# RWKV prompt scan: transposes as quadrant products, state additions of two chunks in one pass, and a new place for W and U0

## The chip, the cores and the metric

The kernel runs on all 8 cores of one Trainium2 chip. Every core runs the same program on its own data. The metric is the device time in microseconds of the slowest core; the median of several runs is quoted. In the profile PE is TensorE (matrix products), PEld its weight loads, DVE is VectorE, ACT is ScalarE, POOL is GpSimd, SP is SyncE, which here issues the DMAs.

## What is computed

One layer of a hybrid decoder: RMSNorm, one combined projection, three groups of heads in parallel (sliding window attention, dilated attention, RWKV-7 time mixing), output projection, squared-ReLU MLP, final norm. The change touches only the RWKV-7 part of the prompt (6 heads of 64, 2048 tokens), which the reference computes token by token:

```python
def step(S, inp):
    r_t, w_t, k_t, v_t, kk_t, a_t = inp
    sa = jnp.einsum('nhij,nhj->nhi', S, -kk_t)
    S = S * w_t[:, :, None, :] + sa[..., None] * (kk_t * a_t)[:, :, None, :] + v_t[..., None] * k_t[:, :, None, :]
    return S, jnp.einsum('nhij,nhj->nhi', S, r_t)
```

Every core scans the whole prompt up to its own 256 tokens, which stand last, and keeps outputs only for those.

## The kernel before

The program is a row of stages: projection, attention of the sample, attention of the prompt, the RWKV scan of the prompt (`rwkv_prompt`), and the output projection with the MLP. The stage after the scan needs its result. The scan works in the chunked form: 8 segments of 256 tokens, each of 4 chunks of 64 tokens (NCH = 4). Heads lie in pairs on the partitions, p = 0 to 2 for the pair (NP3 = 3), h or k = 0, 1 for the half of 64 partitions; b = 0, 1 is the block of 128 tokens and c = 0, 1 the chunk in it.

All four compute engines walk the same list of events, made by `prompt_order` (L2066), each in that order, and an engine does only the part of an event that is its own. Nothing else orders the work: an engine never takes a later event before an earlier one. Semaphores (`W_`, `job`, `done`) hold each event until its inputs exist. In each iteration of the list five segments are in work: `hop` moves the state through segment s-1, `level` inverts segment s, `front` makes the products of segment s+1, `prep` its decays and vectors of segment s+2. The events:

- `A`, `B` (`gram`, L2262): products of two 64-token sides, 64x64 operands. A pair of events (both k) is issued together, its products alternate over the four 64x64 quadrants of the array: `half(k)` picks the rows, `half(c)` the columns. `A` goes through ACT (copy, L2475) and SP to DRAM, from where POOL takes the 16x16 blocks and inverts them (`inverse`, parts 0 to 4); SP brings them back for `Q` and `V1`.
- `T` i (`turn`, L2281): transposes of beta (0), kappa (1), v (2) and alpha (3) of a segment, as three transposes of 128x128 (L2286) for each block b; ACT copies each bank out (L2485).
- `Bv` (L2295), `Q`, `V1`, `V2`, `V3` (`level`, L2319): the inverse; each waits for the DVE or ACT pass over the one before (L2495, L2594).
- `WU` (`solve`, L2330): the products W and U0 of a segment, four banks, copied by ACT (L2501). `M` (L2349): the chunk's transition matrix, taken up by DVE (L2600).
- `N` g (`add`, L2354): what chunk g adds to the state. For each p and h a product of `bt` and U0 (L2369) and one of `kt` and v (L2370) go one after the other into the same 64x64 part of one bank; c is fixed in an event. `MS` g (`move`, L2391) adds the transition of the old state to that bank, and DVE multiplies the result by a factor to the new state (L2616); `MS` g waits for the state g-1. `yN`, `yS` are the same for the outputs, in the last segment alone.
- `prepare` steps P1 to P13 (`FIRST_MIX` = 13): P13 mixes the decay input (DVE L2628) and ACT takes a tanh; P1 a projection (PE L2406) and the other mixes on DVE; P2 tanh on ACT, a scale on POOL (L2729), squares of the keys on ACT; P3 a projection (PE L2411) and the scan on DVE (L2642, then L2645, L2648, L2650); P4 and P5 more vectors (DVE L2653) and the sum of squares (PE L2421), exponentials on ACT; P6 a maximum on DVE (L2656) and a square root on ACT (L2547, with a table load); P7 the reciprocal on DVE (L2662); P8 its spread (PE L2426); P9 and P10 the vectors alpha, beta, kappa on DVE (L2666 to L2677), which the next `A` and `B` wait for.

PSUM: every product event takes the next of 5 banks (`RING`), and waits till what stood there 5 events before has been taken out. The order of one iteration, before (from L2091):

```python
out += add(0) + P_(FIRST_MIX) + read(0)
out += sides(front, "B", a)
out += go(0) + out_of(0) + sides(end, "B2", l) + P_(1) + add(1) + read(1)
```

The 38 steps of the sample's own RWKV (`SampleRwkv`, small products on the `cs_` tiles) are put behind prepare events.

Of the kernel before, what the change touches and what calls it, by code (L numbers as in the profile page):

```python
# [25 lines left out]
ACT = mybir.ActivationFunctionType  # L26
# [12 lines left out]
T = SEQ + NS  # L39
NT_OWN = OWN + NS  # L40
HD = 64
# [1636 lines left out]
NP3 = 3  # L1678
# [389 lines left out]
def prompt_order():  # L2068

    def iteration(s):
        a, l, h, p = s + 1, s, s - 1, s + 2
        front = 0 <= a < NSEG
        level = 0 <= l < NSEG
        hop = 0 <= h < NSEG
        prep = 0 <= p < NSEG  # L2080
        end = l == NSEG - 1
        tell = lambda on, *events: [(e[0], e[1:], e[-1]) for e in events] if on else []
        P_ = lambda i: tell(prep, ("prepare", i, p))
        sides = lambda on, kind, seg: tell(on, (kind, 0, seg), (kind, 1, seg))
        inv = lambda i: tell(front, ("inverse", i, a))
        add = lambda g: tell(hop, ("N", g, h))
        go = lambda g: tell(hop, ("MS", g, h))
        read = lambda g: tell(hop and h == NSEG - 1, ("yN", g, h))
        out_of = lambda g: tell(hop and h == NSEG - 1, ("yS", g, h))
        out = []  # L2090
        out += tell(s == -2, ("prepare", 0, p))  # L2091
        out += tell(hop, ("factor", h))
        out += sides(front, "A", a) + sides(end, "A2", l)
        out += add(0) + P_(FIRST_MIX) + read(0)
        out += sides(front, "B", a)
        out += go(0) + out_of(0) + sides(end, "B2", l) + P_(1) + add(1) + read(1)
        out += tell(front, ("T", 0, 0, a), ("T", 0, 1, a))
        out += go(1) + out_of(1)
        out += tell(front, ("T", 3, 0, a), ("T", 3, 1, a))
        out += P_(2) + inv(0)  # L2100
        out += sides(level, "Q", l)
        out += inv(1) + P_(3) + add(2) + read(2)
        out += sides(front, "Bv", a)
        out += go(2) + out_of(2)
        out += sides(level, "V1", l)
        out += inv(2) + P_(4)
        out += tell(front, ("T", 1, 0, a), ("T", 1, 1, a))
        out += P_(5) + add(3) + read(3)
# [26 lines left out]
def rwkv_prompt(nc, outer, projT, lateT, shared, early, late, state_out, sample_state_out, stale):  # L2135
# [25 lines left out]
    with ExitStack() as ctx:  # L2161
# [81 lines left out]
        def tensor_walk(e):  # L2243
# [8 lines left out]
            def job(event):  # L2252
                n = job_number[event]
                if n >= RING:
                    W_(*evicted(jobs[n - RING]))
                return bank_of(event)

            def done(event, mm):
                kind, args, seg = event
                E.done(mm, (kind, *args[:-1]), seg)  # L2260
# [17 lines left out]
                            if (b, p) == blocks[-1] and c:  # L2278
                                done(pair[k], mm)

            def turn(event, i, b, seg):  # L2281
                W_(V, ("beta", "kappa", "mixed", "alpha")[i], seg)
                bank = job(event)
                for p in range(NP3):
                    x = zs[:, 6 + p, tile(b)] if i == 2 else (be_, ka_, None, al_)[i][seg % 2][:, p, tile(b)]
# [48 lines left out]
            def maps(event, c, seg):  # L2334
# [10 lines left out]
                for b, p in blocks:  # L2345
                    for h in both:
                        for k in both:
# [3 lines left out]
                            if (b, p) == blocks[-1] and h:  # L2351
                                done(pair[k], mm)

            def add(event, g, seg):  # L2354
                b, c = divmod(g, 2)
                kind = event[0]
                W_(S, ("WUs", 1, 1), seg)
                if kind == "N":
                    W_(S, ("Ts", 1, 1), seg)
                else:  # L2360
                    W_(V, ("B2v", 1), seg)
                bank = job(event)
                for p in range(NP3):
                    for h in both:
                        u, x = unit(h, b, p), 2 * p + h
                        out = bank[half(h), HD * p:HD * (p + 1)]
                        U0, v = WU_[seg % 2][half(c), u, CB:2 * CB], vt_[seg % 4][half(c), b, x, :]
                        if kind == "N":
                            e.matmul(out, bt_[seg % 3][half(c), b, x, :], U0, start=(p == 0), stop=False, skip_group_check=True)  # L2369
                            mm = e.matmul(out, kt_[seg % 3][half(c), b, x, :], v, start=False, stop=False, skip_group_check=True)  # L2370
                        else:
                            e.matmul(out, U0, GA2[half(c), u, :], start=(p == 0), stop=False, skip_group_check=True)
                            mm = e.matmul(out, v, GB2[half(c), u, :], start=False, stop=False, skip_group_check=True)
                E.done(mm, (kind, NCH * seg + g), 0)

            def move(event, g, seg):
# [57 lines left out]
            def finish(event, i, seg):  # L2434
# [11 lines left out]
                if i == 8:  # L2446
# [3 lines left out]
                    E.done(mm, "vback", seg)  # L2450

            walk({"A": gram, "A2": gram, "B": gram, "B2": gram, "T": turn, "Bv": values, "Q": level, "V1": level, "V2": level,
                  "V3": level, "WU": solve, "M": maps, "R": maps, "N": add, "yN": add, "MS": move, "yS": move,
                  "prepare": prepare, "finish": finish, "sample": beside})

        def scalar_walk(e):
# [11 lines left out]
            def gave(event, a):  # L2468
                S.done(a, evicted(event)[1], event[2])
# [7 lines left out]
            def turn(event, i, b, seg):  # L2477
                took(event)
                if i == 3:
                    W_(E, ("WU", 1, 1), seg - 2)  # L2480
                    dst = AB_[seg % 2][:, :, 0:CB].rearrange("p (h b k) c -> p b k h c", h=2, b=NT)[:, b]
                else:
                    W_(E, ("N", last_of(seg - (4 if i == 2 else 3))), 0)
                    dst = (bt_, kt_, vt_)[i][seg % (4 if i == 2 else 3)][:, b, :, :].rearrange("p (k h) c -> p k h c", h=2)
                gave(event, e.activation(dst, wide(event).rearrange("p k (h c) -> p k h c", h=2), ACT.Copy))  # L2485

            def values(event, h, seg):
                took(event)
# [834 lines left out]
```

## Time and profile before

| | us |
|---|---|
| runs: median (lowest, highest) of 3 | 1189.89 (1186.97, 1197.04) |
| the profiled execution, its own time | 1196.19 |
| its span on core 1, the slowest (others from 1152.3) | 1194.4 |
| PE busy, share of the span | 932.1 (78%) |
| DVE, ACT, POOL busy | 646.3, 458.4, 361.1 |
| the scan on core 1, from the first `A` to the start of the next stage | 617 to 956 |

The profile comes from one execution on core 1. A row of a timeline reads: start, length, engine, line of the kernel, operation, out<-in tiles, rows*columns of the array, count; in brackets the idle time before it and who ended it. Each fp32 matmul leaves two records, a transpose one. "issue" as releaser means that the engine waited for nothing that the profile shows. PEclk is the granted TensorE clock as a share of full speed.

### The profile page before, as it was taken

The page shows a single profiled execution, that of the slowest core. Times are in us where ns is not written, and L with a number is a line of the kernel's source. Part 1 is how long each engine was busy: PE and PEld are TensorE (multiplying, and loading weights), DVE is VectorE, ACT ScalarE, POOL GpSimd, SP SyncE. Part 2 cuts the span into 40 slices and gives each one's busy share as a digit, 9 for nine tenths or more (in the row PEclk, how much of TensorE's full clock was granted, in tenths as well). Part 3 has the DMA queues.
Part 4 walks back from the last instruction along what each step waited for, and adds up shares of the span by engine and source line. Part 5 has one row for each costly group of instructions (what it writes and reads, how often), then busy time and mean ns, then how long its engine had stood idle before and what let it go on. Part 6 is the DMA issues. An engine that isn't in the chain of part 4 may idle for free. (4 is left out here: it accounts for less than half of the span.)

```text
span 1194.4 us, 24466 instructions; the slowest of 8 cores (1152.3 to 1194.4 us)
## 1 busy us (share of the span) xinstructions
PE 932.1 (78%) x10121; PEld 851.3 (71%) x10121; DVE 646.3 (54%) x1012; ACT 458.4 (38%) x770; POOL 361.1 (30%) x448
## 2 busy tenths in 40 slices
PE   2364778698796899557655779999887779999996
PEld 2364758697796899344534668787777679999996
DVE  2132773877785651243355857446852457665443
ACT  3241452152152232352155567255541145454331
POOL 0262552574672300110115554153523001221000
PEclk9788889699898899788767979667998979999998
DMA  8467429246337243582622252122111255555552
GB/s 131 82 118 77 89 67 158 76 150 195 87 108 165 87 127 122 139 244 55 81 39 46 51 50 42 24 43 58 23 21 21 81 133 168 179 184 187 177 177 89
DMA packets 113486, 124.01 MB, mean 104 GB/s; under 512 B 52088, under 2 KB 93372, under 8 KB 110176
## 3 DMA queue, kind: packets, MB, share of 16 engines
q1 hardware_dynamic: 113376, 122.45, 42.7%
q8 instruction: 81, 1.33, 0.5%
q14 instruction: 29, 0.24, 0.1%
HBM read 102.29 MB, written 20.13 MB: 102 GB/s over the span
## 5 line engine op out<-in xcount | busy, mean ns | idle before, releaser
L347 PE MATMUL p_bank<-p_hh,p_wh 128*128 128x342 f32 (+1 forms) x500 | 166.6, 333 | 47.7 <-DVE p_stage L741 46.2
L348 PE MATMUL p_bank<-p_hl,p_wh 128*128 128x342 f32 (+1 forms) x500 | 164.2, 328 | 0.0
L347 PEld LDWEIGHTS p_bank<-p_hh,p_wh 128*128 128x128 f32 x500 | 96.7, 193 | 52.7 <-issue 44.7
L3140 DVE TENSOR_TENSOR l_first_w_low<-l_first_w,l_wh 128x1024 fp32r<-128x1024 f32 x54 | 66.9, 1240 | 60.0 <-ACT l_wh L3089 60.0
L348 PEld LDWEIGHTS p_bank<-p_hl,p_wh 128*128 128x128 f32 x500 | 97.3, 195 | 0.0
L349 PE MATMUL p_bank<-p_hh,p_wal 128*128 128x342 f32 (+1 forms) x260 | 86.7, 333 | 0.0
L347 PE MATMUL p_bank<-p_wvh,p_xh 128*128 128x384 f32 (+2 forms) x136 | 54.1, 398 | 40.2 <-DVE p_xl L690 40.2
L3089 ACT ACTIVATE l_wh<-l_first_w 128x1024 fp32r<-128x1024 f32 x54 | 56.9, 1056 | 65.8 <-DMA l_first_w<-w_late 57.9
L349 PE MATMUL p_bank<-p_hh,p_wsl 128*128 128x342 f32 x240 | 77.6, 323 | 0.0
L3060 PE MATMUL l_bank<-l_u_high,l_wh 128*128 128x260 f32 x256 | 73.6, 287 | 0.0
L3060 PE MATMUL l_bank<-l_h_high,l_wh 128*128 128x260 f32 x256 | 72.8, 284 | 0.6 <-DVE l_h_low L3154 0.6
L501 POOL TENSOR_TENSOR p_squares<-p_squares 128x512 f32<-128x512 f32 (+3 forms) x34 | 43.4, 1277 | 97.2 <-ACT p_squares L538 95.9
L3061 PE MATMUL l_bank<-l_u_low,l_wh 128*128 128x260 f32 x256 | 72.4, 283 | 0.0
L3061 PE MATMUL l_bank<-l_h_low,l_wh 128*128 128x260 f32 x256 | 72.3, 282 | 0.0
L3211 POOL TENSOR_TENSOR l_u<-l_u 128x260 f32<-128x260 f32 x32 | 24.2, 756 | 156.2 <-DVE l_u L3164 156.2
L483 POOL TENSOR_TENSOR p_wsr<-p_war 128x512 f32<-128x512 f32 x15 | 26.1, 1742 | 118.5 <-PE p_bank L349 79.1
L741 DVE TENSOR_TENSOR p_stage<-p_stage,p_bank 128x342 f32<-128x342 f32 x105 | 50.3, 504 | 18.5 <-PE p_bank L349 12.7
L347 PEld LDWEIGHTS p_bank<-p_wvh,p_xh 128*128 128x128 f32 (+1 forms) x136 | 28.8, 212 | 42.6 <-DVE p_xl L690 40.5
L569 ACT ACTIVATE p_wh<-p_war 128x1536 fp32r<-128x1536 f32 x15 | 22.3, 1487 | 90.6 <-PE p_bank L349 57.2
L3062 PE MATMUL l_bank<-l_u_high,l_first_w_low 128*128 128x260 f32 x192 | 54.2, 282 | 0.0
L3062 PE MATMUL l_bank<-l_h_high,l_first_w_low 128*128 128x260 f32 x192 | 54.1, 282 | 0.0
L348 PE MATMUL p_bank<-p_wvl,p_xh 128*128 128x384 f32 (+2 forms) x136 | 52.0, 382 | 0.0
(427 smaller groups left out, 2679.4 us busy)
## 6 DMA issues: line engine op xcount, KB each, us to landing
l_first_w<-w_late SPq DMA_DIRECT2D x54, 512.0 KB, 3.4
p_war<-w_fm SPq DMA_DIRECT2D x20, 1024.0 KB, 7.3
out_projT<-p_stage SPq DMA_DIRECT2D x30, 342.0 KB, 7.4
l_wr<-w_late SPq DMA_DIRECT2D x18, 512.0 KB, 3.4
cp_z<-out_projT SPq DMA_DIRECT2D x8, 896.0 KB, 7.9
p_xr<-xT SPq DMA_DIRECT2D x11, 512.0 KB, 13.2
p_rows<-xT SPq DMA_DIRECT2D x4, 1368.0 KB, 14.5
p_k<-out_projT SPq DMA_DIRECT2D x3, 1024.0 KB, 8.4
```

What stands on the lines that cost most here:

```text
L347: pe.matmul(out, wh_, mh, start=first, stop=False)
L348: pe.matmul(out, wh_, ml, start=False, stop=False)
L349: return pe.matmul(out, wl_, mh, start=False, stop=last)
L483: pool.tensor_tensor(s1, a21, a22, ALU.add).then_inc(summed, 1)
L501: pool.tensor_tensor(to[:, 0:k, 0:n], squares[:, 0:k, 0:n], squares[:, k:2 * k, 0:n], ALU.add).then_inc(folded, 1)
L741: dve.tensor_tensor(keep(q, to, n), keep(q, of, n), pbank(q, p, n), ALU.add).then_inc(joined, 1)
L3060: pe.matmul(out(n), w, high[:, k0 + k, :], start=(first and k == 0), stop=False)
L3061: pe.matmul(out(n), w, low[:, k0 + k, :], start=False, stop=False)
L3062: mm = pe.matmul(out(n), v, high[:, k0 + k, :], start=False, stop=(last and k == UNIT_K - 1))
L3089: act.activation(wh[u % NH][:, :, :], wr[u % NR], ACT.Copy).then_inc(w_high, 1)
L3140: dve.tensor_tensor(wl[u % NR], wr[u % NR], wh[u % NH][:, :, :].bitcast(F32), ALU.subtract).then_inc(w_low, 1)
L3211: pool.tensor_tensor(ur[:, j, :], ur[:, j, :], ur[:, j, :], ALU.mult).then_inc(u_scaled, 1)
```

## The change

Three edits. (1) `turn` makes each transpose from 64x64 products with a 64x64 identity, over both banks at once: 24 products for a pair of events instead of 6 transposes of 128x128; its banks now hold one side h each instead of one block b, and ACT copies accordingly. (2) `N` is issued for two chunks together by `add_pair`: 24 products that go around the four quadrants instead of twice 12. (3) The order: `N` 1 stands with `N` 0, `N` 3 with `N` 2; `MS` 0 comes ahead of `B`, `MS` 1 right behind it and ahead of P1; `MS` 3 comes right behind `Bv`, ahead of `V1`; P6 moves ahead of `T` 2, P7 ahead of `V3`, and the first half of `WU` ahead of P8, the second half behind it.

```diff
-        add = lambda g: tell(hop, ("N", g, h))
+        add = lambda g: tell(hop, ("N", g, h), ("N", g + 1, h))
...
         out += add(0) + P_(FIRST_MIX) + read(0)
+        out += go(0) + out_of(0) + sides(end, "B2", l)
         out += sides(front, "B", a)
-        out += go(0) + out_of(0) + sides(end, "B2", l) + P_(1) + add(1) + read(1)
+        out += read(1) + go(1) + out_of(1) + P_(1)
         out += tell(front, ("T", 0, 0, a), ("T", 0, 1, a))
-        out += go(1) + out_of(1)
         out += tell(front, ("T", 3, 0, a), ("T", 3, 1, a))
         out += P_(2) + inv(0)
         out += sides(level, "Q", l)
         out += inv(1) + P_(3) + add(2) + read(2)
+        out += go(2) + out_of(2)
         out += sides(front, "Bv", a)
-        out += go(2) + out_of(2)
+        out += read(3) + go(3) + out_of(3)
         out += sides(level, "V1", l)
         out += inv(2) + P_(4)
         out += tell(front, ("T", 1, 0, a), ("T", 1, 1, a))
-        out += P_(5) + add(3) + read(3)
+        out += P_(5)
         out += sides(level, "V2", l)
-        out += go(3) + out_of(3) + inv(3)
+        out += inv(3) + P_(6)
         out += tell(prep, ("T", 2, 0, p), ("T", 2, 1, p))
-        out += P_(6)
+        out += P_(7)
         out += sides(level, "V3", l)
-        out += inv(4) + P_(7) + P_(8)
+        out += inv(4)
+        out += tell(level, ("WU", 0, 0, l), ("WU", 0, 1, l))
+        out += P_(8)
         out += tell(p + 1 < NSEG, ("prepare", 0, p + 1))
-        out += tell(level, ("WU", 0, 0, l), ("WU", 0, 1, l), ("WU", 1, 0, l), ("WU", 1, 1, l))
+        out += tell(level, ("WU", 1, 0, l), ("WU", 1, 1, l))
...
-            def turn(event, i, b, seg):
+            def turn(event, i, h, seg):
+                if h:
+                    return
                 W_(V, ("beta", "kappa", "mixed", "alpha")[i], seg)
-                bank = job(event)
-                for p in range(NP3):
-                    mm = e.transpose(bank[:, TB * p:TB * (p + 1)], x, idt[:, :])
-                done(event, mm)
+                pair = [("T", (i, k, seg), seg) for k in both]
+                banks = [job(e_) for e_ in pair]
+                for b, p in blocks:
+                    for c in both:
+                        for k in both:
+                            mm = e.matmul(banks[k][half(c), at(b, p)], x, id64[half(k), :], start=True, stop=True)
...
+            def add_pair(event, g, seg):
+                if g % 2:
+                    return
+                W_(S, ("WUs", 1, 1), seg)
+                W_(S, ("Ts", 1, 1), seg)
+                pair = [("N", (g + c, seg), seg) for c in both]
+                banks = [job(e_) for e_ in pair]
+                for p in range(NP3):
+                    for k in both:
+                        for h in both:
+                            for c in both:
+                                mm = e.matmul(out, left, right, start=(p == 0 and k == 0), stop=False, skip_group_check=True)
```

## Rows read from the trace of the kernel before

**Rows 1.** The page, its first line.
```profile
span 1194.4 us, 24466 instructions; the slowest of 8 cores (1152.3 to 1194.4 us)
```

**Rows 2.** Windows of core 1: PE, PEld, DVE, ACT, POOL busy; PEclk; DMA.
```profile
617.00:956.00 339.00, 277.62 (x5554) 242.54 (x5554) 197.22 (x377) 155.87 (x348) 121.59 (x262) 0.83 0.24 41
...
760.00:811.00 51.00, 47.81 (x706) 42.89 (x703) 24.06 (x48) 20.32 (x46) 16.10 (x33) 0.63 0.19 31
848.00:885.00 37.00, 30.96 (x661) 26.29 (x652) 27.41 (x48) 21.02 (x44) 14.57 (x33) 0.95 0.14 20
```

**Rows 3.** Who PE waited for, 617 to 945: us in total, times, longest.
```profile
PE cp_pb L2426 <- DVE cp_ksum L2662: 22.1, 7, 6.9
PE cp_ring L2276 <- DVE cp_be L2675: 9.8, 3, 4.2
PE cp_ring L2319 <- issue: 5.8, 2, 5.5
```

**Rows 4.** Timeline of PE, the iteration from 848.
```profile
848.25 0.93 PE L2276 MATMUL cp_ring<-cp_al,cp_be 64*64 64x64 f32 x48
848.97 0.33 PE L2369 MATMUL cp_ring<-cp_WU,cp_bt 64*64 64x64 f32 x4
...
849.56 0.33 PE L2370 MATMUL cp_ring<-cp_vt,cp_kt 64*64 64x64 f32 x4
850.10 0.56 PE L2276 MATMUL cp_ring<-cp_al,cp_ka 64*64 64x64 f32 x20 [0.21 <-DVE cp_factor L2610]
...
854.64 0.87 PE L2286 MATMUL cp_ring<-cp_idt,cp_be 128*128 128x128 f32 x6
855.44 0.56 PE L2391 MATMUL cp_ring<-cp_Sd,cp_MT 64*64 64x64 f32 x12
...
857.13 1.61 PE L2319 MATMUL cp_ring<-l_first_w,cp_GAo 64*64 64x64 f32 x48 [0.32 <-DVE cp_Sd L2616]
...
862.66 1.56 PE L2319 MATMUL cp_ring<-l_first_w,cp_Q 64*64 64x64 f32 x47
```

**Rows 5.** Timeline of PE where the clock is half.
```profile
773.93 0.48 PE L2369 MATMUL cp_ring<-cp_WU,cp_bt 64*64 64x64 f32 x4
...
775.46 1.54 PE L2286 MATMUL cp_ring<-cp_idt,cp_be 128*128 128x128 f32 x6
```

**Rows 6.** Timeline of DVE, the iteration from 848.
```profile
852.60 0.35 DVE L2616 TENSOR_TENSOR cp_Sd<-cp_ring,cp_factor 128x192 f32<-128x192 f32 x1
...
859.43 2.99 DVE L2642 TENSOR_TENSOR_SCAN cp_cs<-cp_scm,cp_lw 128x256 f32<-128x256 f32 x3 [2.45 <-POOL cp_lw L2729]
...
863.65 0.96 DVE L2650 TENSOR_TENSOR cp_lw<-cp_cs,cp_lw 128x768 f32<-128x768 f32 x1
864.53 0.35 DVE L2616 TENSOR_TENSOR cp_Sd<-cp_ring,cp_factor 128x192 f32<-128x192 f32 x1
```

**Rows 7.** Timeline of all engines, the end of the iteration from 811.
```profile
837.29 1.28 ACT L2547 ACT_TABLE_LOAD   x1
...
839.04 1.75 DVE L2662 RECIPROCAL cp_ksum<-cp_ksum 96x256 f32<-96x256 f32 x1 [0.20 <-ACT cp_ksum L2547]
...
840.84 1.56 PE L2426 MATMUL cp_pb<-cp_ksum,rw_hback 96*128 96x256 f32 x6 [2.60 <-DVE cp_ksum L2662]
842.33 4.50 PE L2330 MATMUL cp_ring<-cp_AB,cp_Va 64*64 64x128 f32 x48
...
847.20 0.96 DVE L2675 SCALAR_TENSOR_TENSOR cp_be<-cp_be,cp_cs 128x768 f32<-128x768 f32 x1
```

**Rows 8.** Timeline of PE, W and U0 with no wait ahead.
```profile
901.16 2.84 PE L2330 MATMUL cp_ring<-cp_AB,cp_Va 64*64 64x128 f32 x48
```

**Rows 9.** The page, its instruction queue: packets, MB, share of the queues' span.
```profile
q8 instruction: 81, 1.33, 0.5%
```

**Rows 10.** Timelines of PE, the same place of one `B` on cores 0 and 7.
```profile
798.63 0.52 PE L2276 MATMUL cp_ring<-cp_al,cp_ka 64*64 64x64 f32 x20 [0.56 <-issue]
...
795.75 0.79 PE L2276 MATMUL cp_ring<-cp_al,cp_ka 64*64 64x64 f32 x20 [2.66 <-issue]
```

More of the change, by code:

```diff
@@ L2279, in gram @@
                                 done(pair[k], mm)
-            def turn(event, i, b, seg):
+            def turn(event, i, h, seg):
+                if h:
+                    return
                 W_(V, ("beta", "kappa", "mixed", "alpha")[i], seg)
-                bank = job(event)
-                for p in range(NP3):
-                    x = zs[:, 6 + p, tile(b)] if i == 2 else (be_, ka_, None, al_)[i][seg % 2][:, p, tile(b)]
-                    mm = e.transpose(bank[:, TB * p:TB * (p + 1)], x, idt[:, :])
-                done(event, mm)
+                pair = [("T", (i, k, seg), seg) for k in both]
[3 more added lines that the diff above has]
+                        for k in both:
+                            x = (zs[half(k), 6 + p, piece(b, c)] if i == 2 else
+                                 (be_, ka_, None, al_)[i][seg % 2][half(k), p, piece(b, c)])
+                            mm = e.matmul(banks[k][half(c), at(b, p)], x, id64[half(k), :], start=True, stop=True)
+                            if (b, p) == blocks[-1] and c:
+                                done(pair[k], mm)
             def values(event, h, seg):
@@ L2352, in maps @@
                                 done(pair[k], mm)
+            def add_pair(event, g, seg):
[3 more added lines that the diff above has]
+                W_(S, ("Ts", 1, 1), seg)
+                b = g // 2
+                pair = [("N", (g + c, seg), seg) for c in both]
[4 more added lines that the diff above has]
+                            for c in both:
+                                u, x = unit(h, b, p), 2 * p + h
+                                out = banks[c][half(h), HD * p:HD * (p + 1)]
+                                U0, v = WU_[seg % 2][half(c), u, CB:2 * CB], vt_[seg % 4][half(c), b, x, :]
+                                left, right = (kt_[seg % 3][half(c), b, x, :], v) if k else (bt_[seg % 3][half(c), b, x, :], U0)
+                                mm = e.matmul(out, left, right, start=(p == 0 and k == 0), stop=False, skip_group_check=True)
+                                if p == NP3 - 1 and k and h:
+                                    E.done(mm, ("N", NCH * seg + g + c), 0)
             def add(event, g, seg):
@@ L2357, in add @@
                 W_(S, ("WUs", 1, 1), seg)
[L2358 to L2361, printed above, removed]
+                W_(V, ("B2v", 1), seg)
                 bank = job(event)
@@ L2367, in add @@
                         U0, v = WU_[seg % 2][half(c), u, CB:2 * CB], vt_[seg % 4][half(c), b, x, :]
[L2368 to L2373, printed above, removed]
+                        e.matmul(out, U0, GA2[half(c), u, :], start=(p == 0), stop=False, skip_group_check=True)
+                        mm = e.matmul(out, v, GB2[half(c), u, :], start=False, stop=False, skip_group_check=True)
                 E.done(mm, (kind, NCH * seg + g), 0)
@@ L2452, in tensor_walk @@
             walk({"A": gram, "A2": gram, "B": gram, "B2": gram, "T": turn, "Bv": values, "Q": level, "V1": level, "V2": level,
-                  "V3": level, "WU": solve, "M": maps, "R": maps, "N": add, "yN": add, "MS": move, "yS": move,
+                  "V3": level, "WU": solve, "M": maps, "R": maps, "N": add_pair, "yN": add, "MS": move, "yS": move,
                   "prepare": prepare, "finish": finish, "sample": beside})
@@ L2475, in gram, with turn @@
                 S.done(e.activation(GAr[:, side(h), :], six(event), ACT.Copy), ("Ar", h), seg)
-            def turn(event, i, b, seg):
+            def turn(event, i, h, seg):
                 took(event)
@@ L2480, in turn @@
                     W_(E, ("WU", 1, 1), seg - 2)
-                    dst = AB_[seg % 2][:, :, 0:CB].rearrange("p (h b k) c -> p b k h c", h=2, b=NT)[:, b]
+                    dst = AB_[seg % 2][:, side(h), 0:CB]
                 else:
                     W_(E, ("N", last_of(seg - (4 if i == 2 else 3))), 0)
-                    dst = (bt_, kt_, vt_)[i][seg % (4 if i == 2 else 3)][:, b, :, :].rearrange("p (k h) c -> p k h c", h=2)
-                gave(event, e.activation(dst, wide(event).rearrange("p k (h c) -> p k h c", h=2), ACT.Copy))
+                    of = (bt_, kt_, vt_)[i][seg % (4 if i == 2 else 3)]
+                    dst = of[:, :, :, :].rearrange("p b (k h) c -> p (b k) h c", h=2)[:, :, h, :]
+                gave(event, e.activation(dst, six(event), ACT.Copy))
             def values(event, h, seg):
```

## The prediction

> **What bounds the kernel now.** I read the page first: 1194.4 us of span on core 1, the slowest [rows 1]. The profiled execution took 1196.19 us, so 1.8 us lie around the span; the median of the runs is 1189.89, 6.3 below it. I work the sum on the profiled execution and move the difference onto the median. The windows say how large the place of the change is: the scan lasts 339 us, with PE busy 277.62 us and no other engine above 198 [rows 2]. The stage behind it begins when it ends, so what the scan gains or loses is gained or lost whole. But PE busy is not PE at work: the granted clock is 0.83 on the mean [rows 2], a mix of 2.4 and 1.2 GHz, and PE waits too. The list of waits names for whom: 22.1 us in 7 waits for the reciprocal, ahead of P8 (2.6 us in a usual iteration), and 9.8 us in 3 for beta, ahead of `A` [rows 3]. So two rings share an iteration of about 37 us: PE's own row of work, and a chain through ACT, POOL and DVE (tanh, scan, exponentials, square root, reciprocal, P8, beta) that ends at the next `A`. In rows 7 they end nearly together: beta is done at 848.16 (847.20 + 0.96) and `A` starts at 848.25 [rows 4, 7].
>
> **N by pairs.** The 48 records of `A` on four quadrants go by in 0.72 us, until `N` starts (848.25 to 848.97). The 24 records of one `N` take 0.71 us (848.97 to the last group at 849.56 and its share of 0.12) [rows 4]: two quadrants only, and half the pace. A pair in the new form has 48 records on four quadrants, so 0.72 instead of 1.42: 0.7 us saved at full clock. At half, one `N` lasts 1.53 us (773.93 to 775.46) [rows 5] and a pair in the new form some 1.5 (twice the 0.72 of full clock), so 1.5 are saved. There are 2 pairs in each of 8 segments: at most 16 x 0.7 = 11.2 us at full clock.
>
> **T as quadrant products.** Six transposes stand for 0.80 us (854.64 to 855.44) [rows 4]; in the new form 48 records at the pace of `A` stand for 0.72. At half clock 1.54 against about 1.5 [rows 5]. That is 0.1 us a pair, 4 pairs a segment; I take 0.3 us per iteration. The ACT copies have the same shape; the first can start only when both banks are done, some 0.3 us later, while ACT has its other work: nothing.
>
> **The order, first half.** I put the iteration's zero at its `A` (848.25). New: `A` to 0.7; the pair `N` needs the bank of `M` 0 and so DVE, to about 2.0; `MS` 0 to 2.5; `B` to 3.2 (before it ended near 3.1). `MS` 1 needs state 0, which DVE makes behind the two `A` passes and the first mix, at 3.2 to 3.55 (before it stood even behind the `B` passes, at 852.60 = 4.35 [rows 6]). PE waits 0.4. Then P1, `T` 0, `T` 3 to about 7.1 and `Q`, which before started at 857.13 = 8.9 [rows 4]. So 1.8 us are gained up to `Q`. ACT's copies of `T` come 0.9 earlier, so the scan on DVE starts at 10.3 instead of 859.43 = 11.2 and the passes behind it end at 15.5 instead of 864.61 = 16.4 [rows 6].
>
> **The new wait.** `MS` 3 now stands ahead of `V1` and needs state 2, and DVE comes to state 2 only behind the whole of P3: 864.53 before [rows 6]. `MS` 2 was then the last thing ahead of `V1`, so `V1` ran from 862.66 = 14.4 while DVE was in the scan [rows 4]. Now `Bv` ends at about 13.7, state 2 is there at 15.6, `MS` 3 runs to 16.3 and `V1` starts then. PE stands 2.0 us; behind `MS` 3 are `V1`, `T` 1, the sum of squares and `V2`, and their passes on DVE and ACT. `V1` is 1.9 us later, `V2` only 0.4, as `N` 3 no longer stands between them. The bound is 0 (if the scan is so early that the state is there) to 2.9 us a time; I take what is left at `V2`, 0.4.
>
> **The order, second half.** Before: `V3`, then 2.60 us of wait for the reciprocal, P8, `WU`, `M`, `A` [rows 7]. Now the reciprocal (1.75 us) is ahead of the two `V3` passes on DVE, and the square root ahead of `T` 2 on ACT. But ACT comes to its table load (1.28 us [rows 7]) only behind the exponentials, which stand behind the copies of `T` 1, and those are late with `V1`. I get the reciprocal at 23.1 to 24.9 and the `V3` pass at 25.4, where `V3` itself ends at 23.1. So PE waits 2.4 us in front of `WU` instead of 2.6 in front of P8: the wait has changed its place. P8 then comes behind half of `WU`, which at the granted clock of that place is 2.25 us (half of 4.50) and 1.4 at full (half of 2.84) [rows 7, 8]. Beta is done 7.3 us behind the start of P8 (840.84 to 848.16) [rows 7]. So the chain is 1.4 to 2.3 us longer there, less 0.9 from the earlier scan; PE's own row is 0.3 to 1 us shorter. Where beta is the later of the two (half of the iterations), that costs about 1; where PE is, it gains about 0.5.
>
> **Instructions.** The edit adds 4 x 42 records a segment, 1344 in all, and as many weight loads, to 5554 and 5554 [rows 2]: 24% more in the scan. In the middle of a `B`, between its 25th and 28th record and with nothing to wait for, PE stands 0.56 us on core 0 and 2.66 on core 7 [rows 10]. As it is the same place of the program on both, I take it for the fetching of instructions. The waits of this kind add up to some 9 us in the scan of core 1 (the 5.5 at `Q` in rows 3 is another thing, the blocks coming back from POOL), so 24% more of them is 2.2 us. The bounds are 0 and 10 (four times as much, as the new records lie in a dense row). They come over a queue of their own, 81 packets and 1.33 MB in the whole span [rows 9], so 16.4 KB each. No other DMA is added or moved: SP has its own list, and POOL's parts keep their order among themselves.
>
> **The sum**, per iteration as above: five full iterations. In four of them at mostly full clock two at +1 and two at -0.5, and 0.25 in each for the part of `V2`'s 0.4 that is not in beta's chain: +2. In the iteration from 760 to 811, at clock 0.63 and PE busy 47.81 of 51 [rows 2], PE is the bound and both `N` pairs count, 3.0, less 0.5 for new waits: -2.5. The first `level` iteration has no `N`, only the later P8: +0.7. The iteration of the last inversion runs into the wait for POOL's blocks whatever it does (the 5.5 in rows 3): 0. The end, where only the state goes on and PE is in line: two pairs, -1.4, and `MS` 3 ahead of `V1` +0.3. Instructions +2.2. Together +2 - 2.5 + 0.7 - 1.1 + 2.2 = +1.3 us, 1197.5 for the profiled execution, 1191.2 on the median: 1191. A measurement of this kernel tells about 1% (12 us) from no change. The likeliest case alone spans 1181 to 1199.
>
> **Rivals.** (1) It gives all that it takes out: PE is the bound throughout and the waits close up. 11.2 from `N`, 2.4 from `T` (8 x 0.3), 9 from the earlier `Q` (5 x 1.8), less 2.2 for instructions, are 20.4 us: 1169.5. For it: PE busy 82% of the scan. Against it: PE waits in each iteration for a chain that does not get shorter [rows 3, 7]. 0.12. (2) The clock. The scan stands at half clock for about a third of its time (0.83: 2 x 0.17 x 339 = 115 us). If products on quadrants hold the clock up where transposes let it drop, a third of the loss comes back: of those 115 us full clock would save 57, two thirds of it where PE is in line, 38; a third of that comes to 13, and what else I forecast stays: 1178, and 1172 if it is half. For it: the half stretch at 775 has the transposes in it [rows 5]. Against it: from 848 to 885, with the same transposes, the clock is 0.95 [rows 2]. 0.15. The Trainium skill (TensorE: Matmul & The Clock Gate, "Part 4: PE-mode transpose") says that the full clock doesn't engage for transposes, as they don't count as busy in the same way. By that rule the time is rival 2's; by the row of 848 to 885 it is mine. (3) Slower: the wait of `MS` 3 for state 2 decides. It is in line from the point where `V2` comes later than before by more than PE's slack at `A` (about 0.1 us at 848 [rows 4, 7]). If `V1`'s 1.9 us go through to `V3`, the square root and P8, and P8 is another 2 behind `WU`, an iteration grows by 3; a wait of 2 us more also drops the clock for the products behind it, as P8's wait does to `WU` (4.50 against 2.84 [rows 7, 8]): 6 x 2.6 = 16 us, 1206. For it: DVE's order is fixed. Against it: `N` 3 leaves the row and `Q` is earlier. 0.20. (4) The edit does not raise the pace of `N` (two products still add into one quadrant's bank, and 48 records take 1.4): then 3 more than mine, 1194, within my range. 0.05. My own: 0.48.
>
> **Range and chances.** 1172 to 1207 takes in rivals 2 and 3 and the upper part of rival 1, whose 1169.5 lies just outside. Faster by over 1% is rival 1 and most of rival 2 with the edge of mine: 0.27. Slower by over 1%: 0.19. Within: 0.54.
>
> **What would show it.** `N` groups of 48 records in 0.72 us; transposes as 48 records in as much; PE waiting for the state (L2616) ahead of `MS` 3 by about 2 us in full-clock iterations, and ahead of `MS` 1 by under 1; the reciprocal off the list of PE's waits and the pass of `V3` (L2594) on it with 2 to 2.5 us a time; more "issue" waits inside dense groups; iterations as long as before within 1 us; clock in the scan 0.80 to 0.87. Wrong I am if PE finds the `V3` pass ready, if the scan's clock is above 0.92, or if `A` waits for beta in every iteration by over 2 us.

## The result, and the profile after

The changed kernel takes 1196.17 us (median of 21 runs, 1185.5 to 1220.08), the kernel before, run beside it, 1196.44 (21 runs, 1177.67 to 1221.04). The medians hide a difference, as in some runs half of the cores worked at a lower granted clock; without those runs the ratio is 1.0073, 95% interval 1.0040 to 1.0106. That is slower by 5 to 13 us: small, but clear of zero. The forecast was 1191, a ratio of 1.001. The profiled execution took 1202.14 us.

The page of the changed kernel, its first line and its instruction queue (packets, MB, share), as [rows 1, 9]:

```profile
span 1200.4 us, 27123 instructions; the slowest of 8 cores (1171.9 to 1200.4 us)
...
q8 instruction: 91, 1.49, 0.5%
```

The windows of core 1 (length; PE, PEld, DVE, ACT, POOL busy; clock; DMA share; GB/s): the scan from the first `A` to the stage behind it, as [rows 2], and six stretches of 5 us in it:

```profile
609.00:951.00 342.00, 259.26 (x6810) 226.15 (x6810) 187.24 (x365) 153.25 (x345) 121.99 (x262) 0.82 0.27 41
655.00:660.00 5.00, 5.00 (x116) 4.49 (x114) 3.40 (x5) 5.00 (x14) 3.94 (x7) 0.93 0.94 77
660.00:665.00 5.00, 1.07 (x57) 0.99 (x53) 3.47 (x5) 2.25 (x5) 4.37 (x9) 1.00 0.92 71
665.00:670.00 5.00, 1.14 (x13) 0.49 (x12) 0.00 (x0) 0.61 (x2) 3.83 (x16) 0.60 0.14 19
820.00:825.00 5.00, 3.65 (x97) 2.93 (x92) 2.19 (x2) 5.00 (x13) 2.90 (x4) 1.00 1.00 70
825.00:830.00 5.00, 0.00 (x0) 0.00 (x0) 2.88 (x5) 0.00 (x0) 4.22 (x11) 0.64 0.92 65
830.00:835.00 5.00, 1.18 (x22) 1.21 (x24) 0.23 (x1) 0.00 (x0) 3.90 (x15) 0.50 0.71 136
```

On this core PE's busy time in the scan fell by 18 us (277.62 to 259.26), and the scan still grew from 339 to 342: PE stands 83 us of it instead of 61. Twice it stands for most of 10 us, and each time the DMA engines are over 0.9 busy when it begins. Who it waited for, the same kernel and core, 609 to 951 (us in total, times, longest), as [rows 3]:

```profile
PE cp_ring L2279 <- DVE cp_be L2699: 13.2, 7, 4.1
PE cp_ring L2340 <- DVE cp_Va L2618: 11.6, 6, 3.0
PE cp_ring L2414 <- issue: 9.8, 2, 9.5
PE cp_ring L2295 <- issue: 8.7, 2, 7.8
PE cp_ring L2414 <- DVE cp_Sd L2640: 8.6, 6, 2.0
PE cp_pb L2449 <- DVE cp_ksum L2686: 6.1, 1, 6.1
```

The forecast waits are there: the reciprocal (22.1 us in 7) is left with the first iteration alone, the `V3` pass (L2618) and the state ahead of `MS` 3 (L2640) have come. Two waits of 9.5 and 7.8 us are on "issue": for nothing that the profile shows as a releaser. The timeline of PE in the iteration from 855, as [rows 4]:

```profile
855.34 0.93 PE L2279 MATMUL cp_ring<-cp_al,cp_be 64*64 64x64 f32 x48 [1.03 <-DVE cp_be L2699]
856.72 0.34 PE L2380 MATMUL cp_ring<-cp_WU,cp_bt 64*64 64x64 f32 x8 [0.46 <-DVE cp_MT L2624]
...
857.32 0.33 PE L2380 MATMUL cp_ring<-cp_vt,cp_kt 64*64 64x64 f32 x8
...
859.25 0.56 PE L2414 MATMUL cp_ring<-cp_Sd,cp_MT 64*64 64x64 f32 x12 [0.28 <-DVE cp_Sd L2640]
...
861.23 0.93 PE L2295 MATMUL cp_ring<-rw_id,cp_be 64*64 64x64 f32 x48
861.98 0.88 PE L2295 MATMUL cp_ring<-rw_id,cp_al 64*64 64x64 f32 x48
862.68 1.58 PE L2329 MATMUL cp_ring<-l_first_w,cp_GAo 64*64 64x64 f32 x48
...
871.30 0.56 PE L2414 MATMUL cp_ring<-cp_Sd,cp_MT 64*64 64x64 f32 x12 [1.86 <-DVE cp_Sd L2640]
871.67 1.50 PE L2329 MATMUL cp_ring<-l_first_w,cp_Q 64*64 64x64 f32 x45
...
882.69 1.53 PE L2340 MATMUL cp_ring<-cp_AB,cp_Va 64*64 64x128 f32 x24 [2.01 <-DVE cp_Va L2618]
```

Six groups of 8 `N` records go by in 0.72 us (856.72 to 857.32 and a share of 0.12), 48 records of `T` in 0.75 and 0.70. `MS` 1 waits 0.28, `Q` starts 7.34 us behind `A` (forecast 7.1, before 8.9), `MS` 3 waits 1.86 and `V1` starts at 16.33 (forecast 16.3). Up to `V1` the step list is right almost to the tenth. But the lengths of the iterations, worked out from the starts of `A` in all eight cores' traces (mean, us; iteration 6 runs to the product behind the scan), are not:

```
from the A before level    -1     0     1     2     3     4     5     6    sum 0 to 6
kernel before            33.8  33.6  37.3  39.8  48.7  34.7  38.1  59.6   291.8
changed kernel           33.7  37.3  39.0  40.0  43.5  41.1  37.6  59.6   298.0
```

Iterations 0 and 4 grew by 3.7 and 6.4 us, and there most of the "issue" waits lie. Waits on "issue" of over 0.3 us from the first `A` to the last, counted the same way, are 3.8 us before and 14.9 after, of which 5.1 and 5.7 in these two.

The first line of the table needs care. In that execution the granted clock from the first `A` to the last was 0.775 on cores 4 to 7 and 0.827 on cores 0 to 3; in the changed kernel's it was 0.844 and 0.816. On cores 0 to 3 alone the sum goes from 285.2 to 299.2, and iteration 3 from 46.9 to 44.0 instead of 48.7 to 43.5.

What PE waits for can be seen in the DMA queues. First the timeline of PE in the changed kernel, then its queues (packets, MB, share) in two windows that follow each other, 657 to 666 and 666 to 668, core 1:

```profile
660.26 0.81 PE L2295 MATMUL cp_ring<-rw_id,cp_ka 64*64 64x64 f32 x39
668.86 0.49 PE L2295 MATMUL cp_ring<-rw_id,cp_ka 64*64 64x64 f32 x7 [7.79 <-issue]
```
```profile
q1 hardware_dynamic: 631, 0.64, 90.3%
```
```profile
q1 hardware_dynamic: 29, 0.02, 4.4%
q8 instruction: 1, 0.02, 2.9%
```

The first window has no packet of instructions at all, while q1 carries the load of `z` for the next segment but one (896 KB in one DMA, on SP's list behind the blocks of the inverse). The one packet, of 16.4 KB, moves in the second window, when that load has run dry, and PE goes on at 668.86, just behind it, in the middle of the products of `T` 1. The second stall on this core lies between the last group of `N` 3 and `MS` 3:

```profile
824.03 0.30 PE L2380 MATMUL cp_ring<-cp_vt,cp_kt 64*64 64x64 f32 x8
833.82 0.48 PE L2414 MATMUL cp_ring<-cp_Sd,cp_MT 64*64 64x64 f32 x4 [9.49 <-issue]
```

There no packet of instructions moved from 815 to 831, and one did at 831.2.

### The profile page after: what moved, and what is told of

It reads as the page before. It is cut to its first block and busy times, and to the rows that moved or that the text cites. A ratio compares the mean times of both kernels' runs of the same rounds, so it can differ in the third digit from the quotient of the medians.

```text
span 1200.4 us, 27123 instructions; the slowest of 8 cores (1171.9 to 1200.4 us)
## 1 busy us (share of the span) xinstructions
PE 924.1 (77%) x11465; PEld 843.4 (70%) x11465; DVE 635.2 (53%) x1012; ACT 458.0 (38%) x770; POOL 364.4 (30%) x448
## 3 DMA queue, kind: packets, MB, share of 16 engines
q8 instruction: 91, 1.49, 0.5%
## 5 line engine op out<-in xcount | busy, mean ns | idle before, releaser
L690 DVE TENSOR_TENSOR p_xl<-p_xr,p_xh 128x1024 fp32r<-128x1024 f32 (+1 forms) x12 | 25.8, 2152 | 57.4 <-ACT p_squares L538 57.4
L731 DVE TENSOR_TENSOR p_wal<-p_war,p_wh 128x1536 fp32r<-128x1536 f32 x15 | 34.5, 2303 | 38.5 <-POOL p_wsr L488 33.4
```

Of the source, the lines that this page charges most:

```text
L731: dve.tensor_tensor(low, raw, wslot(wh[q % 2], A11, 3).bitcast(F32), ALU.subtract).then_inc(w_low, 1)
```

## The experiments

Each was run beside the kernel before, in three sets on three chips: the first four; then the load in pieces on both kernels and the best version; then the other four. The first figure is the ratio to the kernel before of the same set, with its 95% interval. "Scan" is the sum of iterations 0 to 6 as above, from one profiled execution, mean of the cores; issue waits are counted as above. The two disagree by some us in several places below. One reason is that a ratio goes by the slowest core of several runs; another that what lies outside these iterations, with almost the same code in all, took 870 to 884 us in the mean of the cores, from one execution to another. So a difference is called shown where both agree.

Theory F: T on quadrants brings so many instructions that PE runs out of them. Its rival, theory O: the waits that the new order brought cost the time.

**T alone.** The kernel before with the new `turn` on PE and ACT.

```diff
-                    mm = e.transpose(bank[:, TB * p:TB * (p + 1)], x, idt[:, :])
...
+                            mm = e.matmul(banks[k][half(c), at(b, p)], x, id64[half(k), :], start=True, stop=True)
```

> The kernel before with edit (1) alone: T as quadrant products, N and the order as before. Theory F (the changed kernel loses to the fetching of instructions: 1344 more matmuls and as many weight loads, and PE standing idle at a block of instructions when the DMA queues are full of the next segment's z) expects 1.004 to 1.012 of before, with 'issue' waits of several us inside dense groups of PE in the scan, other places than before. Theory O (it loses to the new waits of the order: MS 3 for state 2, W and U0 for the V3 pass, beta) expects 1.000, within 2 us, as the order is the old one and T takes as long as before.

Measured: 1.0117 (1.0063 to 1.0171), scan 309.9, 18.1 more than before (on cores 0 to 3 308.4 against 285.2); issue waits 19.4 us instead of 3.8. That is theory F's case.

**T taken back.** The changed kernel with the old transposes (the same diff, reversed).

> The changed kernel with T as the old transposes: N by pairs and the new order stay. Theory F expects 0.994 to 1.001 of before: the 5 to 9 us waits at the T 1 products of the iterations s = 0 and s = 4 go, and what N by pairs saves is seen. Theory O expects 1.004 to 1.008, as all new waits stay: MS 3 for state 2 (8.6 us in the scan), W and U0 for the V3 pass (10.4 us).

Measured: 0.9883 (0.9836 to 0.9929), below even F's range, scan 280.4, issue waits 4.9. The rest of the change gains 1.2% by the ratio and 11 us in the scan, though only 4 on cores 0 to 3 (281.2 against 285.2): that it gains is shown, how much is not. T on quadrants costs 18 us of scan in this pair and in the one before; by the ratios it is 1.9% here and 1.2% there.

**MS 3 behind V1.** The changed kernel with

```diff
-        out += read(3) + go(3) + out_of(3)
         out += sides(level, "V1", l)
+        out += read(3) + go(3) + out_of(3)
```

> The changed kernel with MS 3 (and yN 3, yS 3) behind V1 instead of ahead of it, so that V1 no longer stands behind the wait for state 2; T 1 then waits for state 3, which DVE makes behind the V1 passes. Theory O expects 2 to 6 us less than the changed kernel (1.003 to 1.006 of before), PE's wait for the state ahead of MS 3 under 0.5 us and up to 1 us ahead of T 1. Theory F expects no change beyond 2 us on the mean (1.007), though single stalls at blocks of instructions move.

Measured: 0.9979 (0.9937 to 1.0022), below both cases, scan 296.1, issue waits 18.7, more than the changed kernel's 14.9. Against the changed kernel that is 0.9% by the ratios and 2 us by the scans. PE's waits for the state did not go away: of 8.0 us, 4.1 stood then ahead of `V1` and 1.8 ahead of `T` 1 (mean of the cores, first `A` to last). The place seems to cost something; how much, between 2 and 11 us, is not settled by this pair.

**The old place of WU.** The changed kernel with the old order of P6, `T` 2, `V3`, P7, P8 and `WU`.

> The changed kernel with P6, P7 and WU where they stood before (P6 behind T 2, P7 and P8 ahead of the whole WU). Theory O, if the later P8 is what costs: 3 to 6 us less than the changed kernel, the wait for the V3 pass (10.4 us) gone and the one for the reciprocal (2.6 us a time, some 15 us) back, the wait for beta smaller than 13 us. Theory F, and the forecast that this wait has only changed its place, expect within 2 us of the changed kernel: 1.005 to 1.009 of before.

Measured: 1.0090 (1.0052 to 1.0129), scan 303.8, 6 more than the changed kernel. PE waited 23.7 us for the reciprocal again and not for the `V3` pass. Theory O, by which this gains 3 to 6 us, is out for the place of `WU`.

**The load of z in seven pieces.** The decisive one. PE's program is untouched; of SP's one DMA seven are made, each started at a later row of POOL's inverse (and the count that the reader waits for follows).

```diff
-                sp.dma_start(z[:, 3:10, 0, 1:W + 1], projT[ZK:WB, :, t0:t0 + W].rearrange("z p t -> p z t")).then_inc(z_in, 16)
+                for k in range(7):
+                    if seg >= 2:
+                        G.wait(sp, ("row", (0, 1, 3, 5, 7, 8, 9)[k]), seg - 2)
+                    sp.dma_start(z[:, 3 + k, 0, 1:W + 1], projT[ZK + k, :, t0:t0 + W]).then_inc(z_in, 16)
```

> The changed kernel, with the load of the next segment but one (z, seven planes in one DMA that SP starts behind the blocks of the inverse) cut into seven DMAs of one plane, each started when POOL has come to a further row of the inverse. The bytes are the same, and nothing of PE's program is changed. In the changed kernel PE stands in the dense products of T 1 for the fetching of instructions, 5.1 us in the iteration from A(0) and 4.4 in that from A(4) (mean of the cores), and both stalls lie in stretches where the DMA engines are 0.9 to 1.0 busy with that load. Theory (the fetch of a block of instructions queues behind the load): with the load spread, the two stalls fall under 1.5 us each, the scan is 5 to 9 us shorter than the changed kernel's 298.0, ratio to the kernel before 0.996 to 1.002. Rival (dense small products outrun the fetch by themselves, whatever the DMA engines do): the stalls stay at 4 to 5 us at the same record numbers, ratio 1.005 to 1.010. Second rival: the spread load is late for the shift of the next segment, POOL and all behind it wait, ratio above 1.01.

Measured: 0.9896 (0.9844 to 0.9948), better than the theory's own range, scan 291.2, issue waits 1.0 us instead of 14.9. The windows of this kernel, core 1, the scan and the stretch with the same products (columns as above), its queue from 657.5 to 660, and the timeline of PE behind it:

```profile
612.00:931.00 319.00, 247.99 (x6809) 217.62 (x6810) 189.46 (x365) 153.42 (x345) 119.51 (x262) 0.87 0.24 44
655.00:660.00 5.00, 5.00 (x110) 4.42 (x109) 2.46 (x3) 5.00 (x15) 3.11 (x4) 0.91 0.02 6
660.00:665.00 5.00, 4.18 (x168) 3.63 (x168) 4.90 (x9) 4.97 (x14) 4.42 (x8) 1.00 0.41 80
```
```profile
q8 instruction: 1, 0.02, 2.7%
```
```profile
659.58 1.50 PE L2329 MATMUL cp_ring<-l_first_w,cp_Q 64*64 64x64 f32 x45
...
660.98 0.87 PE L2295 MATMUL cp_ring<-rw_id,cp_ka 64*64 64x64 f32 x46
661.78 0.63 PE L2444 MATMUL cp_pb<-cp_tB,rw_hsum 128*32 128x256 f32 x6
```

The packet comes before PE needs it, and the 46 records of `T` 1 run through. The same instructions at the same pace: it was the transfer in front of the fetch, not their number by itself. The size of the gain is less sure than its cause: 1.8% by the ratios (some 21 us), 6.8 us by the scans, where the wait for beta took up part of it (13.0 to 17.8 us).

**The same on the kernel before.**

> The same cut of the load in the kernel before, where PE has about half as many stalls for instructions, of some 7 us in all in the scan (mean of the cores), besides the wait for POOL's blocks. Theory: 2 to 4 us less, ratio 0.996 to 0.999. Rival: 0.999 to 1.001. If the blocks of the inverse now come back faster because the load no longer shares the engines with them, that is the same theory for another transfer.

Measured: 0.9953 (0.9901 to 1.0004), scan 285.4, issue waits 1.7 instead of 3.8. The ratio is a little better than the theory's range, but its interval just reaches no change, and on cores 0 to 3 the scan is as long as before (285.1 against 285.2). A gain is not shown here. With the load out of the way the changed kernel's ratio is 0.6% under this one's, though its scan is 5.8 us over it: which of the two is faster so is not settled.

**The boundary moved.** The changed kernel with the first `A` (an iteration that waits for the reciprocal anyway) issued twice, so that everything behind it stands 48 records later in the stream.

```diff
-                for b, p in blocks:
+                twice = (2 if kind == "A" and seg == 0 else 1) * blocks
+                for n, (b, p) in enumerate(twice):
...
-                            if (b, p) == blocks[-1] and c:
+                            if n == len(twice) - 1 and c:
```

> The changed kernel with the 48 products of the first A issued twice (same result, in an iteration that waits for the reciprocal anyway), which moves every later boundary between blocks of instructions by 48 records against the work. In the changed kernel PE stands at record 3598 (in T 1 of the iteration from A(0)) and at 6975 or 6851 (from A(4)). If the stall comes from where the boundary happens to fall, it goes away or shrinks below 1.5 us in both places, ratio 0.995 to 1.002. If it comes from PE running through more than one block of instructions while the load of z holds the fetch back, one boundary always falls into the load: the stalls are at the same record numbers, so 48 records earlier in the work (in V1 and T 1's start instead of T 1's end), and of about the same size, 3 to 8 us; ratio 1.004 to 1.010.

Measured: ratio 0.9941 (0.9899 to 0.9983), but scan 298.3 and issue waits 14.5, as the changed kernel's. The timeline of PE of this kernel, core 1:

```profile
662.36 1.44 PE L2330 MATMUL cp_ring<-l_first_w,cp_Q 64*64 64x64 f32 x42
668.78 0.37 PE L2330 MATMUL cp_ring<-l_first_w,cp_Q 64*64 64x64 f32 x2 [4.98 <-issue]
```

On this core the stall has moved 48 records earlier in the work, to `V1`, and stands at the same record of the stream (3599; 3598 without the shift). Three cores stall there and five at the next boundary, 125 records on; the mean in iteration 0 is 5.7 us against 5.1. That is the second case's picture. The ratio is not: it came out 1.3% under the changed kernel's and below both cases, and the scan does not show why (outside it the cores took 872 us in this execution and 884 in the changed kernel's, in the mean). Ratios of different sets can thus be off by as much as 1.3%.

**The best version.** The changed kernel with T as transposes and `MS` 3 behind `V1`; then with the load spread as well.

> The changed kernel with T as transposes again and MS 3 behind V1, so that of the change N by pairs, the earlier MS 0 to MS 2 and the new place of WU are left. If the two gains are independent (T as transposes 0.988 to the kernel before, MS 3 behind V1 about 0.991 to the changed kernel): 0.979, range 0.976 to 0.983. Rival (both take away slack at the same place, since with MS 3 behind V1 the wait for state 2 only moved to V1 and P8's chain is the end of the iteration anyway): as with T back alone, 0.986 to 0.990.

> The same as the run beside it (T as transposes, MS 3 behind V1) and the load of z spread over the rows of the inverse. Theory of the queueing behind the load: 1 to 4 us less than the run beside it, as with transposes PE has few stalls left (at Q and V1 of the iteration from A(3), 3.9 us together). Rival: no difference within 0.2%.

Measured: 0.9856 (0.9799 to 0.9912), scan 280.0, issue waits 6.5; with the load spread 0.9844 (0.9781 to 0.9907), scan 275.9, issue waits none. The first lies at the rival's edge: behind the transposes' return, moving `MS` 3 gave 0.3%, within the error. Transposes do not keep PE clear of the fetch either: in the first version each core had one "issue" wait of 4.3 to 7.4 us, six of the eight at the products of `V1` in iteration 3, and with the load spread all of them went. By the ratios that is worth 0.1%, the rival's case, by the scans 4.1 us, the theory's: not settled. Both beat both kernels; the last has the lowest ratio of all, 1171.9 us in the median beside 1193.61 for the kernel before.

**T on quadrants once more, with no load in the way.**

> The changed kernel (T as quadrants) with MS 3 behind V1 and the load of z spread. Against the run with T as transposes, MS 3 behind V1 and the load spread (0.984 to the kernel before) this changes T alone, now without the load in the way of the instructions. If the whole cost of T on quadrants was the fetch behind the load: within 0.3% of that run, 0.981 to 0.988. If products on quadrants also cost PE or the chain something by themselves (both banks must be done before ACT can copy the first): 0.989 to 0.994. If they hold TensorE's clock up, as the rival of the prediction had it: under 0.980 and a granted clock in the scan above that run's.

Measured: 0.9888 (0.9838 to 0.9938), scan 286.8, issue waits 1.3. Between the two first cases by its ratio, 0.4% over the version with transposes, and 10.9 us over it by its scan (the two traced executions took 1185.25 us, 1.9 over their median, and 1168.84, 3.1 under it). With the load in the way T on quadrants had cost 1.9% and 18 us, so by the ratios most of its cost was the fetch, by the scans 7 of 18. A part of the rest can be named. ACT's copies of `T` 1 in the version with transposes and in this one, core 1, iterations 0 to 5 (busy, mean ns | idle ahead of them):

```profile
L2501 ACT ACTIVATE cp_kt<-cp_ring 128x384 f32<-128x384 f32 x12 | 5.3, 486 | 4.0 <-PE cp_ring L2289 3.6
```
```profile
L2509 ACT ACTIVATE cp_kt<-cp_ring 128x384 f32<-128x384 f32 x12 | 5.2, 485 | 7.1 <-PE cp_ring L2295 7.1
```

The copies are as long as before, but ACT stands 3.1 us more ahead of them, 0.5 in each segment, as both banks are only done together (2.3 to 5.0 more on cores 0 to 3). ACT is on the way to the table load, the reciprocal and the `V3` pass, so that may be 3 of the 11 us; no run takes this wait away alone, and the rest is not settled.

**N by pairs without the pace.** The best version with the two `N` of a pair one behind the other, at the same place.

```diff
-                for p in range(NP3):
-                    for k in both:
-                        for h in both:
-                            for c in both:
+                for c in both:
+                    for p in range(NP3):
+                        for h in both:
+                            for k in both:
```

> The best version so far (T as transposes, MS 3 behind V1, load spread; 0.984) with the two N of a pair issued one behind the other on two quadrants, at the same place in the order. It takes the pace alone out of the change. By the prediction's sum a pair at half pace costs 0.7 us at full clock and 1.5 at half, 16 pairs: at most 11 us. If PE is in line at both places: 0.990 to 0.994. If the waits for state, beta and the V3 pass take most of it up: 0.985 to 0.988. N groups of 24 records in 0.7 us each, two in a row.

Measured: 0.9966 (0.9924 to 1.0008) against 0.9844, scan 285.5 against 275.9. The timeline of PE of this kernel, first and last group of a pair:

```profile
865.04 0.34 PE L2373 MATMUL cp_ring<-cp_WU,cp_bt 64*64 64x64 f32 x4 [0.45 <-DVE cp_MT L2616]
...
866.33 0.22 PE L2373 MATMUL cp_ring<-cp_vt,cp_kt 64*64 64x64 f32 x1
```

1.3 us from the first to the last record (865.04 to 866.33) for what takes 0.72 on four quadrants. The pace of `N` is worth 9.6 us in the scan and 1.2% by the ratios of two sets, more than either case expected. PE's busy time falls by 13 us between the two (212.4 to 199.4, first `A` to last, mean of the cores) and the clock rises from 0.828 to 0.863, while the waits for beta and the `V3` pass stay as they were (17.5 and 11.2 us, 18.7 and 10.6). Whether the shorter row holds the clock up is not shown: in the last experiment, also with `N` by pairs, it is 0.837.

**The old place of WU in the best version.** The edit of the fourth experiment.

> The best version so far (T as transposes, MS 3 behind V1, load spread; 0.984) with the old order of P6, T 2, V3, P7, P8 and WU. PE then waits 2.3 to 2.6 us for the reciprocal ahead of P8 instead of 1.5 to 2.5 us for the V3 pass ahead of WU, and beta starts 1.4 to 2.3 us earlier against PE's row. In the changed kernel this edit alone was 1.009 against 1.007, no difference. Theory: the same here, 0.982 to 0.987. Rival: with the other waits gone the chain to beta decides (A waits 1.3 to 4.3 us for it), the old order is better: 0.976 to 0.981.

Measured: 0.9906 (0.9858 to 0.9953), above both ranges, scan 278.0 against 275.9. The intervals of the two versions overlap; the new place is no worse, and both pairs lean to its side. The rival is out. In its own set this version, with `N` by pairs, is 0.6% under the one with single `N`, though that has the new place of `WU`.

## Why the forecast time was right and its sum was not

1191 forecast, and the ratio puts it at 1199 on the forecast's scale: inside the range, at the upper edge of the likeliest case's own. That it came so near is luck: two terms missed by about as much as the whole answer or more, with opposite signs.

- **The fetching of instructions: +2.2, bounds 0 and 10.** This step failed. The waits on "issue" went from 3.8 to 14.9 us, 11.1 more, above even the upper bound, and T on quadrants as a whole costs 18 us of scan. The number of instructions rose by 24%, but the stall is not in proportion to it. The places where PE stalls are 125 records or so apart, or a multiple of that, so a packet holds that many with their weight loads. The rest of the picture is worked out from the traces and not seen in them: as long as PE spends longer on such a block than a fetch takes, it loses nothing; during the load of `z` on core 1 no packet moved for 13 us or more (652 to 666, 815 to 831), and where PE works through the block in hand in that time, it stands until the load is through. Before, the transposes (one record for eight) mostly kept the row thin enough: on core 1 no packet moved between 655 and 661 either, and PE did not need one. The rows for a better bound were in the profile: the place of the `z` load, its length, and the records that PE does in that time.
- **N by pairs and the order: -0.9 in the sum without that term.** Also failed, by the other sign: with T as transposes the rest of the change gave 1.2% by the ratio and 11.3 us of scan (4 on cores 0 to 3). I let most of the `N` pace vanish into the waits for beta and the `V3` pass; taken alone it was worth 9.6 us, near the 11.2 that the sum had as its most at full clock. The iteration at half clock, forecast at -2.5, gained 2.9 on cores 0 to 3 (46.9 to 44.0), as forecast; the mean's 5.2 has the lower clock of the other cores before in it.
- **T as quadrants, 0.3 us an iteration gained on PE, ACT's wait nothing.** The groups are as forecast (0.70 to 0.75 us), but ACT's 0.5 us of wait in each segment for the two banks is not nothing, and with no load in the way T on quadrants still cost 10.9 us of scan and 0.4%.
- **`MS` 3's wait of 2.0.** As forecast where it could be seen (1.86; 8.6 us in 6 on core 1), and the later `V1` to 0.03 us. What of it reaches the end, 0.4 an iteration, agrees with the 2 us of scan; the ratios allow more. Rival 3, where it decides, needed 16 us; the third experiment gives 2 to 11, and the loss has another cause, so it did not come true.
- **`WU` waits for the `V3` pass.** 11.6 us in 6 is 1.9 a time instead of 2.4, for a reciprocal that left the list. The move is neutral or a small gain, as summed.
- **Rival 1, full harvest,** was near on `N`. The fetch kept it from coming true, but not alone: without the stalls the changed kernel came to 0.9896 (12 us) and not to the rival's 0.983 (20 us).
- **Rival 2, the clock.** T on quadrants does not hold it up: from the first `A` to the last it is 0.800 before and 0.801 with T alone on quadrants (0.827 and 0.806 on cores 0 to 3); 0.830 in the changed kernel and 0.863 with transposes; 0.851 and 0.863 in the pair without the load. By the rule of the Trainium skill (TensorE: Matmul & The Clock Gate, "Part 4: PE-mode transpose") the quadrant kernels should stand higher; the traces don't bear that out here, and each long stall was followed by a stretch at half clock (0.60 and 0.50 in the windows at 665 and 830).
- **Rival 4** is out: the pace of `N` is as forecast.
- **Iterations within 1 us** was wrong: +3.7, +1.7, +0.2, -5.2, +6.4, -0.5 and 0. On cores 0 to 3 iterations 1 and 2 grew too, by 3.2 and 3.1. Such a list alone shows the sum to be right by cancellation.

## What to carry to other kernels

A term that grows with the number of instructions is not to be costed in proportion. Count the records that PE goes through while the largest transfer of that stretch keeps the DMA engines full, and hold them against one packet's worth (some 125 records with their weight loads here); beyond that PE can stand until the transfer ends. The cure can be outside the engine: the same bytes in seven DMAs, spread over the stretch, took the stalls away (14.9 to 1.0 us) with PE's program unchanged. And a change of several parts whose total is near zero should be taken apart before it is dropped: here a gain of 1.2% and a cost of 1.2 to 1.9% lay in separate functions.

## What the runs showed of the hardware

A stall on "issue" between products with nothing to wait for was a packet of 16.4 KB on the instruction queue that did not move while another queue kept the 16 DMA engines 0.9 busy: 7.8 and 9.5 us on core 1, up to 9.4 in `T` 1 of iterations 0 and 4 on the other cores. It was so on all eight: each of the changed kernel's 16 waits of over 2.5 us ended 2.2 to 2.6 us after the start of one such packet, the first in 9 to 19 us. In the ten of 5 us and more the engines were 0.78 to 1.00 busy till then, in the six shorter ones 0.23 to 0.85. The Trainium skill (Runtime: NRT & Kernel Launch, "Instruction fetch mechanics") describes blocks of 16 KiB, fetched over a queue of the engine's own while the current one runs, and calls the cost of crossing a boundary mostly hidden. The sizes agree (1.49 MB in 91 packets); in these runs it was hidden only while nothing large was in front of it.

With the load spread in the changed kernel, the waits on "issue" that were left between the first `A` and the last were 0.3 to 1.2 us each, at most four on a core.
